# Norm behind the first feed-forward: column sums with ones stationary, square roots per token half, first row of X in token halves

### Which function is being tuned?

```python
def rms_norm(x, g):
    y = x * lax.rsqrt(jnp.mean(x * x, axis=-1, keepdims=True) + EPS)
    return y * g

def swiglu_half(x, pre_g, w_gate, w_up, w_down, post_g):
    h = rms_norm(x, pre_g)
    u = jax.nn.silu(h @ w_gate) * (h @ w_up)
    return x + 0.5 * rms_norm(u @ w_down, post_g)

def run_layer(x, pos, token_mix, ff1, mix, ff2):
    x = swiglu_half(x, *ff1)
    mo, proj = mixer_projections(rms_norm(x, mix_pre_g), ...)   # h @ w_in: latents, keys, queries, values
    ...
    x = swiglu_half(x, *ff2)
```

### Which lines change?

The sums over partitions are taken with a matrix of ones as stationary operand and the squares moving, 256 tokens to a matmul, in two PSUM banks, so that every partition holds every token's sum. The root is taken by ScalarE of 128x256 sums per token half into the tile G, and the reciprocal by VectorE in place, 128x256 per half; the transposing step over PSUM (`spread`) is gone, and the rows of X are scaled by G. The first row of X is scaled, added and split into high and low part in token halves, and the first product of the mixer waits by halves for that row. The split of weight chunk 2 on VectorE, which stood behind the 128x4 reciprocals, now stands in the row loop ahead of the addition of row 1. The fillers are 10 matmuls in one place instead of 1, 3 and 5 in three places.

```diff
--- before.py
+++ after.py
@@ -405,7 +405,7 @@
             eng.wait_ge(s, steps[key])
 
         fpre = names("fpre", "sq", "added", "sum", "root", "inv", "spread", "hf", "th", "hi", "lo")
-        fpost = names("fpost", "sq", "acc", "sum", "root", "inv", "spread", "x")
+        fpost = names("fpost", "sq", "acc", "sum", "root", "x")
         pre = names("pre", "hi", "lo", "sq", "pair", "summed", "sum", "root")
         ff = names("ff", "w_hi", "w_lo", "used", "s_done", "snap", "silu", "ut", "u_hi", "u_lo", "tu", "ev11", "ev22", "ev21",
                    "ev12", "yp")
@@ -443,7 +443,9 @@
         def spread_at(bank):
             return PS[:, bank, 0:T]
 
-        POST_SUM, POST_SPREAD, PRE_SUM, PRE_SPREAD = 6, 6, 7, 6
+        PRE_SUM, PRE_SPREAD = 7, 6
+        POST_BANKS = (6, 7)
+        HALF_COLS = (slice(0, HT), slice(HT, T))
 
         def keep_busy(bank, n, tiles=2):
 
@@ -1213,6 +1215,10 @@
             pe.wait_ge(w_lo, c + 1)
 
 
+        def parts_of(k):
+
+            return list(enumerate(HALF_COLS, 1)) if k == 0 else [(k + 2, slice(0, T))]
+
         def fpost_act(act, f, p):
             split_hi(act, 0)
             split_hi(act, 1)
@@ -1225,14 +1231,16 @@
             y_square(act, f, p, KD // 2 - 1, 1)
             act.wait_ge(f["ev12"], gates(len(CHUNKS) - 1, KD // 2 - 1) + KD // 2 + 1)
             nc.scalar.activation(PAIR[:, 0, HT:T], X[:, last, HT:T], ACT.Square).then_inc(p["sq"], 1)
-            act.wait_ge(p["sum"], 1)
-            frame_roots(POST_SUM, D).then_inc(p["root"], 1)
+            for h, bank in enumerate(POST_BANKS):
+                act.wait_ge(p["sum"], h + 1)
+                nc.scalar.activation(G[:, h], PS[:, bank, 0:HT], ACT.Sqrt, bias=EPSC[:], scale=1.0 / D).then_inc(p["root"], 1)
             split_hi(act, 3)
             act.wait_ge(f["used"], PRODUCTS)
             for k in range(KD):
-                act.wait_ge(p["x"], k + 1)
                 g = GROW["mix_pre_g"] + k
-                nc.scalar.activation(H_HI[:, k], X[:, k], ACT.Copy, scale=GCOLS[:, g:g + 1]).then_inc(pre["hi"], 1)
+                for n, cols in parts_of(k):
+                    act.wait_ge(p["x"], n)
+                    nc.scalar.activation(H_HI[:, k, cols], X[:, k, cols], ACT.Copy, scale=GCOLS[:, g:g + 1]).then_inc(pre["hi"], 1)
                 if k >= len(SQ):
                     act.wait_ge(pre["summed"], (k - len(SQ)) // 2 + 1)
                 nc.scalar.activation(SQ[k % len(SQ)], X[:, k], ACT.Square).then_inc(pre["sq"], 1)
@@ -1243,52 +1251,68 @@
         def fpost_dve(dve, f, e):
             split_lo(dve, 0)
             split_lo(dve, 1)
-            dve.wait_ge(e["root"], 1)
-            nc.vector.reciprocal(INV[:, 0:TILES], ROOT[:, 0:TILES]).then_inc(e["inv"], 1)
-            split_lo(dve, 2)
-            dve.wait_ge(x_old, 16)
-            dve.wait_ge(e["spread"], 1)
 
             def low(k):
-                dve.wait_ge(pre["hi"], k + 1)
                 g = GROW["mix_pre_g"] + k
-                nc.vector.scalar_tensor_tensor(out=H_LO[:, k], in0=X[:, k], scalar=GCOLS[:, g:g + 1],
-                                               in1=H_HI[:, k].bitcast(F32), op0=ALU.mult, op1=ALU.subtract).then_inc(pre["lo"], 1)
-
-            for k in range(KD):
+                for n, cols in parts_of(k):
+                    dve.wait_ge(pre["hi"], n)
+                    nc.vector.scalar_tensor_tensor(out=H_LO[:, k, cols], in0=X[:, k, cols], scalar=GCOLS[:, g:g + 1],
+                                                   in1=H_HI[:, k, cols].bitcast(F32), op0=ALU.mult,
+                                                   op1=ALU.subtract).then_inc(pre["lo"], 1)
+
+            def scaled(k, cols):
                 g = GROW["ff1_post_g"] + k
-                nc.vector.scalar_tensor_tensor(out=X[:, k], in0=X[:, k], scalar=GCOLS[:, g:g + 1], in1=spread_at(POST_SPREAD),
+                nc.vector.scalar_tensor_tensor(out=X[:, k, cols], in0=X[:, k, cols], scalar=GCOLS[:, g:g + 1], in1=INVS[:, cols],
                                                op0=ALU.mult, op1=ALU.mult).then_inc(dve_step, 1)
                 steps["dve"] += 1
+
+            INVS = G[:].rearrange("p a n -> p (a n)")
+            for h, cols in enumerate(HALF_COLS):
+                dve.wait_ge(e["root"], h + 1)
+                settle(dve, "dve", dve_step, nc.vector.reciprocal(G[:, h], G[:, h]))
+                scaled(0, cols)
+            dve.wait_ge(x_old, 16)
+
+            for k in range(KD):
+                if k:
+                    scaled(k, slice(0, T))
                 if k in (3, 5):
                     dve.wait_ge(pre["sq"], k - 1)
                     nc.vector.tensor_tensor(SQ[k - 3], SQ[k - 3], SQ[k - 2], ALU.add).then_inc(pre["pair"], 1)
                 if 0 < k < KD - 1:
                     low(k - 1)
-                dve.wait_ge(dve_step, steps["dve"])
-                nc.vector.tensor_tensor(X[:, k], X[:, k], XOLD[:, k], ALU.add).then_inc(e["x"], 1)
+                if k == 1:
+                    split_lo(dve, 2)
+                parts = parts_of(k)
+                for i, (n, cols) in enumerate(parts):
+                    if k:
+                        dve.wait_ge(dve_step, steps["dve"])
+                    else:
+                        dve.wait_ge(dve_step, steps["dve"] - 2 + 2 * i)
+                    nc.vector.tensor_tensor(X[:, k, cols], X[:, k, cols], XOLD[:, k, cols], ALU.add).then_inc(e["x"], 1)
             low(KD - 2)
             low(KD - 1)
             split_lo(dve, 3)
 
         def fpost_pe(pe, p):
+
+            def column_sums(src, h, start, stop):
+                return nc.tensor.matmul(PS[:, POST_BANKS[h], 0:HT], ONES, src[:, HALF_COLS[h]], start=start, stop=stop)
+
             pe.wait_ge(p["acc"], KD - 3)
-            frame_sums(ACC[:], POST_SUM, True, False)
-
+            for h in range(2):
+                column_sums(ACC[:], h, True, False)
             pe.wait_ge(p["sq"], KD - 1)
-            frame_sums(PAIR[:, 0], POST_SUM, False, False, range(TILES // 2))
+            column_sums(PAIR[:, 0], 0, False, False)
             pe.wait_ge(p["sq"], KD)
-            frame_sums(PAIR[:, 1], POST_SUM, False, False)
+            column_sums(PAIR[:, 1], 0, False, True).then_inc(p["sum"], 1)
+            column_sums(PAIR[:, 1], 1, False, False)
             pe.wait_ge(p["sq"], KD + 1)
-            frame_sums(PAIR[:, 0], POST_SUM, False, True, range(TILES // 2, TILES)).then_inc(p["sum"], 1)
-            keep_busy(7, 1)
-            pe.wait_ge(p["inv"], 1)
-            spread(POST_SPREAD).then_inc(p["spread"], 1)
-            keep_busy(7, 3)
-            keep_busy(7, 5)
+            column_sums(PAIR[:, 0], 1, False, True).then_inc(p["sum"], 1)
+            keep_busy(BANKS[NJ % 2][0], 10)
 
         def fpost_pool(pool, p):
-            pool.wait_ge(p["x"], KD)
+            pool.wait_ge(p["x"], KD + 1)
             for dst, name in ((CACHE_KR[:], "cache_rope_rows"), (CACHE[:], "cache_rows"), (KEEP[:], "keep"), (JUNK[:], "junk")):
                 pool.dma_start(dst, a[name]).then_inc(slots_in, 16)
             for dst, name in ((KR[ROPES:QKM, :], "key_mask"), (WUK[:], "w_uk"), (WUV[:], "w_uv"), (C0T[:], "state_cols")):
@@ -1342,6 +1366,9 @@
         def slot_products(n):
             def each(k, hi, lo):
                 for t, (c, rows) in enumerate(FRAMES):
+                    if k == 0 and t % 2 == 0:
+                        nc.tensor.wait_ge(pre["hi"], t // 2 + 1)
+                        nc.tensor.wait_ge(pre["lo"], t // 2 + 1)
                     for i, (w, x) in enumerate(passes(hi, lo, H_HI[:, k, c:c + rows], H_LO[:, k, c:c + rows])):
                         last = nc.tensor.matmul(PS[:, t, 0:n], x, w, start=k == 0 and i == 0, stop=k == KD - 1 and i == 2)
                 return last
@@ -1372,8 +1399,9 @@
                 hi, lo = chunk_tiles(c, 3, LATW)
                 ks = range(3 * i, min(3 * i + 3, KD))
                 for k in ks:
-                    pe.wait_ge(pre["hi"], k + 1)
-                    pe.wait_ge(pre["lo"], k + 1)
+                    if k:
+                        pe.wait_ge(pre["hi"], k + 2)
+                        pe.wait_ge(pre["lo"], k + 2)
                     last = latents(k, hi[:, k - ks[0]], lo[:, k - ks[0]])
                     if k == ks[-1]:
                         last.then_inc(w_used, 1)
```

### What did one profiled run look like?

How to read it: one execution, slowest core, us unless ns; L and a number is a source line. 1 busy time by engine, 2 the same in 40 slices (tenths; PEclk the granted TensorE clock), 3 DMA queues, 4 the chain that set the end, 5 groups by cost and what they waited for, 6 DMA issues and landing times.

```text
span 615.3 us, 10965 instructions; the slowest of 8 cores (612.5 to 615.3 us)
## 1 busy us (share of the span) xinstructions
PE 596.4 (97%) x4155; PEld 531.0 (86%) x4155; DVE 517.9 (84%) x738; ACT 378.9 (62%) x679; POOL 19.4 (3%) x40
## 2 busy tenths in 40 slices
PE   5899999999999999999999999999999899999996
PEld 4899999999999999999998998987789766666663
DVE  2799999889999999799999979678826667999994
ACT  3467666666756555567565655568633637887874
POOL 4000000000000000000000000300002000000000
PEclk8999999999999999999999999999999989999999
DMA  8422422444342325242426621737604575999990
GB/s 227 127 77 79 129 98 66 132 118 114 94 131 76 120 87 137 74 135 69 138 70 205 191 60 70 219 109 242 217 28 152 215 238 185 305 339 347 352 317 20
DMA packets 68666, 94.00 MB, mean 153 GB/s; under 512 B 2680, under 2 KB 59059, under 8 KB 63752
## 3 DMA queue, kind: packets, MB, share of 16 engines
q1 hardware_dynamic: 67168, 90.37, 47.0%
q0 software_dynamic: 1264, 2.88, 1.5%
q10 hardware_dynamic: 184, 0.06, 0.1%
HBM read 92.65 MB, written 0.65 MB: 152 GB/s over the span
## 4 chain that ended last, share of the span: by engine, by line
PE 89%; DVE 6%; ACT 2%; DMA 2%; issue 1%; SPq 0%; DVEq 0%; ACTq 0%
PE PS L560 49%; PE PS L1690 10%; PE PS L1652 7%; PE PS L1467 4%; PE PS L1398 4%; PE PS L606 3%; PE PS L1331 3%; DMA X<-in_x_cols 2%; PE PS L428 2%; PE PS L1591 2%; PE PS L1346 1%; PE PS L1547 1%; PE PS L1581 1%; PE PS L1571 1%; PE PS L1494 1%
## 5 line engine op out<-in xcount | busy, mean ns | idle before, releaser
L560 PE MATMUL PS<-HHI,WQ_LO 128*128 128x256 f32 x560 | 158.6, 283 | 0.0
L560 PE MATMUL PS<-HHI,WQ_HI 128*128 128x256 f32 x560 | 158.6, 283 | 0.0
L560 PE MATMUL PS<-HLO,WQ_HI 128*128 128x256 f32 x560 | 158.6, 283 | 0.0
L662 ACT ACTIVATE WQ_HI<-SB 128x512 fp32r<-128x512 f32 (+1 forms) x128 | 78.4, 614 | 52.9 <-DVE SB L711 30.4
L560 PEld LDWEIGHTS PS<-HHI,WQ_HI 128*128 128x128 f32 x560 | 107.6, 192 | 0.0
L560 PEld LDWEIGHTS PS<-HHI,WQ_LO 128*128 128x128 f32 x560 | 107.6, 192 | 0.0
L560 PEld LDWEIGHTS PS<-HLO,WQ_HI 128*128 128x128 f32 x560 | 107.6, 192 | 0.0
L1203 DVE TENSOR_TENSOR W_LO<-RING,W_HI 128x1024 fp32r<-128x1024 f32 x74 | 87.9, 1219 | 10.0 <-ACT W_HI L1198 9.5
L560 PE MATMUL PS<-UHI,WQ_HI 128*128 128x256 f32 x308 | 87.8, 285 | 1.1 <-DVE ULO L784 0.5
L560 PE MATMUL PS<-ULO,WQ_HI 128*128 128x256 f32 x308 | 87.2, 283 | 0.0
L560 PE MATMUL PS<-UHI,WQ_LO 128*128 128x256 f32 x308 | 87.2, 283 | 0.0
(11 more groups left out here) (372 smaller groups left out, 1172.6 us busy)
## 6 DMA issues: line engine op xcount, KB each, us to landing
RING<-in_w_gu SPq DMA_DIRECT2D x22, 1024.0 KB, 8.5
RAWP<-in_w_ff_gate SPq DMA_DIRECT2D x22, 512.0 KB, 3.9
RAWP<-in_w_ff_up SPq DMA_DIRECT2D x22, 512.0 KB, 5.2
RING<-in_w_dn SPq DMA_DIRECT2D x11, 1024.0 KB, 12.6
RAWP<-in_w_ff_down SPq DMA_DIRECT2D x8, 1024.0 KB, 5.1
RING<-in_w_out SPq DMA_DIRECT2D x4, 1024.0 KB, 5.9
RAWP<-in_w_ff_down SPq DMA_DIRECT2D x4, 768.0 KB, 4.3
X<-in_x_cols SPq DMA_DIRECT2D x4, 512.0 KB, 8.0
```

The lines of the kernel that those rows point to most:

```text
L560: last = nc.tensor.matmul(PS[:, bank, 0:HT], w, h, start=i in (P1, P7, P2) and k == 0 and s == 0, stop=k == n - 1 and s == 2, skip_group_c ...
L662: nc.scalar.activation(wide(WQ_HI[:, i], n), src, ACT.Copy).then_inc(f["w_hi"], 1)
```

### What were the times without the change?

| | |
|---|---|
| median time of 3 runs | 618.08 us |
| the profiled execution's own time | 617.98 us |
| span of its slowest core | 615.3 us |
| TensorE busy | 596.4 us (97%) |
| VectorE busy | 517.9 us (84%) |
| ScalarE busy | 378.9 us (62%) |
| the chain of work that ended last | PE 89%, DVE 6%, ACT 2%, DMA 2%, issue 1% |

### Faster or slower?

New time over old: 1.0063, so slower.

The changed kernel takes 622.41 us (median of 5 runs, 620.74 to 622.96) against 617.94 us before; the ratio is 1.0063, 95% interval 1.0049 to 1.0078, so it is slower by 3.0 to 4.8 us. The forecast was 621.4 us, 618.9 to 623.6. A few executions, with the kernel before among others, took 661 to 690 us at a lower granted clock on the cores of one die; the times and ratios here leave them out. The profiled execution took 622.84 us, its slowest core's span is 620.7 us; the cores' spans run from 615.9 to 620.7 us (before: 612.5 to 615.3).

A forecast was written before the change was run, and what follows sets the result against it. VectorE was taken to bound the changed stretch: reciprocals 4.4, bare split 1.05, halves 0.35, waits 0.1 less 0.2, less the removed 2.05, give +3.6 us (+2.6 with shorter reciprocals). Forecast 621.4 us, range 618.9 to 623.6.

The forecast's parts named there:

- VectorE sets the pace there, not TensorE: Where the change acts, VectorE holds the chain until the fourth row's low part, ending at 378.66 us, releases TensorE.
- The saving on TensorE is hidden: Column sums and half roots should be ready before 366.71 us, so TensorE's saving hides behind VectorE's weight splits.
- The size of a reciprocal: Two added 128x256 reciprocals on VectorE: 2.19 us each at 8 ns a column, 4.4 us together; 1.7 each possible.
- The third weight split is bare: VectorE's third weight split, before done while the factors are spread, is no longer hidden and adds 1.05 us.
- The removed 2.05 us: From VectorE's second weight split to the first row's scaling: small reciprocal, third split and waits, taken off as 2.05 us.
- the small terms: First row in halves adds 0.35 us, waits for the reciprocals' ends add 0.1, a high-part wait of 0.2 goes.
- Carried to the end: Everything behind waits on VectorE's chain, so its delay of +3.6 us reaches the end of the kernel.
- TensorE's clock: TensorE's longer idle time may lower its clock, without cost since the rows wait on VectorE anyway; no size given.
- shorter reciprocals: The case of 128x256 reciprocals on VectorE at 1.7 us each, making the sum +2.6 us instead of +3.6.

### Why was the prediction right, and where its sizes were off?

The main cause of the slowdown is the reciprocal over all partitions. Before, VectorE took one reciprocal of 128x4 there, in 0.18 us; the change makes it take two of 128x256, and they measured 1.75 us each and held the chain 1.67 us each, 3.34 us together, on the engine that this stage waits for. With only these two replaced by products of the same shape (0.42 us), the stage from the first partition sums to the last products of the mixer's latents fell from 28.63 to 25.98 us, against 26.26 in the kernel before. With these two replaced and the bare weight split moved as well, it was 25.56 us, so the other parts of the change, taken together, cost it nothing.

- **VectorE sets the pace there, not TensorE.** Right. In the kernel before, TensorE took up the chain of waits only once the fourth row's low part was there, 14.6 us after the first partition sums; after the change that low part came 2.35 us later in the same measure, and the stage became longer by 2.37 us on the median core. With two such reciprocals added to the kernel before and nothing else, which puts 3.5 us on VectorE, the stage became 3.55 us longer on the one core that kept its clock, and 3.85 us or more on the seven whose TensorE clock fell.
- **The saving on TensorE is hidden.** Right in effect, not in every step. The forecast had the column sums and both half roots ready when VectorE ends its first two weight splits. On core 0 of the changed kernel ScalarE ended the first at 365.91 us, 0.2 us ahead of VectorE, but the second at 366.78, after it; it came in time because the first reciprocal and scaling held VectorE until 368.2.
- **The size of a reciprocal.** The forecast carried on the 8 ns a column from 128x1 and 128x4 to 2.19 us, and named 1.7 as possible. Measured were (1746 - 154) / 255 = 6.2 ns a column. The term of 4.4 us for both was thus 1.0 us too large against the 3.34 on the chain, and with it the sum for this stretch, +3.6 us against +2.35 measured from the splits' end to the fourth row's low part. The Trainium skill, in "VectorE: DVE Perf Modes", section "First, the fixed hardware budget", says that a reciprocal is an iterative divide with a repeat count of 8. No run here shows the repeats; the trace shows a cost by the column about six times that of the scaling, which takes 744 ns for 512 columns and 485 for 256, 1.0 ns a column.
- **The third weight split is bare.** Right, 0.99 us on the chain against 1.05 forecast. With this split moved behind the sixth row's low part and nothing else changed, the fourth row's low part came 0.99 us earlier, but the stage gained only 0.41, because the seventh row then waited for it.
- **The removed 2.05 us and the small terms.** The forecast took off the 2.05 us between the second weight split and the first row's scaling, and put on 0.25 us for halves and waits. Two reciprocals of 1.67 and the split of 0.99 make 4.33 us; less 2.05 that is 2.28, and 2.35 was measured, so halves and waits together cost less than 0.1 us.
- **Carried to the end.** Right: from the last latents to the last product of the second feed-forward the kernels take 217.2 and 217.1 us on the median core. What the forecast did not have is the end: the last store's landing was waited for 2.1 to 2.4 us on the cores of the changed kernel instead of 1.7, and the stretch from the last product on grew from 6.0 to 6.7 us in the median.
- **TensorE's clock.** The forecast said that a longer idle time of TensorE might lower it, without cost since the rows wait on VectorE anyway. In the changed kernel it was not lowered: the granted clock is 1.00 through the whole stage on all eight cores. But the reason given does not hold where it falls: with the two reciprocals added to the kernel before, the seven cores that fell to 0.50 had a stage 0.3 to 1.5 us longer than the one that stayed at 1.00.

That the whole time came near the forecast is in part luck. The 621.4 us stand 3.3 us above the 618.08 us measured ahead of it, between its sum of +3.6 us and the +2.6 us of shorter reciprocals, and two misses stand against each other: a reciprocal term 1.0 us too large, and 0.7 us at the end that was not foreseen.

The 2.37 us of the stage and the 0.7 us of the end make 3.1 us, at the lower end of the 3.0 to 4.8 that the ratio's interval gives. What lies between is not settled. The kernel before, run again later, took 619.34 us in the median of 18 runs, 1.4 us above its first few; against that the 622.41 us are 3.1 us more, but the changed kernel was not run again at that time. In the profiled execution the slowest core ended its first feed-forward, which the change leaves as it was, 3.3 us later than core 0 of the same execution (366.77 against 363.51). Such spreads stand without the change too: with the two reciprocals added to the kernel before, the cores reach that point between 363.3 and 368.3 us. The 1.7 us that this core took more between latents and last product are no part of the difference, since the slowest core of before had them as well. Whether the change has any part in the late arrival is open.

### What carries over to other kernels?

Putting a sum on all partitions saves the step that spreads it, but every pointwise step behind it then works on full columns: cost each at its own rate, since a reciprocal here takes over four times an ordinary operation of its shape, and the trade pays only where that engine is not the one that the next stage waits for. Work that fills a wait becomes bare when the wait is taken away, so the saving is the wait less what stood in it. Of two traces, compare one stage on many cores before the whole spans: here it was alike within 0.1 us on all cores, while the spans of one execution differed by 4.8 us.

### What did the runs show of the hardware?

A 128x256 reciprocal in float32 took 1746 ns where a product of that shape took 418; at four columns the two kinds differed by little (178 ns against 155 to 162). How long TensorE stands idle did not by itself decide its clock: with two reciprocals added to the kernel before it had 3.4 to 3.5 us without work on every core, and was then granted 0.50 (1.2 GHz) on seven of them but 1.00 (2.4 GHz) on the eighth; in the changed kernel two idle times of 1.8 and 1.7 us in the same place left it at 1.00 on all eight. At 0.50 two rows of the latents took 5.03 us on core 0. And with the instructions in the middle of the program changed, its very end took 0.4 to 0.8 us longer, together with an instruction load beside the last store; whether the load is the cause was not tested.
